# Seven-product loop of the last feed-forward block: weight sums on GpSimd, a new order on VectorE and ScalarE, the third block's norm begun earlier

**Profiler page.** One profiled execution on the slowest core, in us unless ns is written; L12 is line 12 of the kernel. 1 busy time (PEld: TensorE's weight loads), 2 busy tenths in 40 slices (PEclk: granted clock), 3 DMA queues, 4 the chain that ended last, 5 costly groups with the idle time before them and its releaser, 6 DMA issues.

```text
span 1917.6 us, 31976 instructions
## 1 busy us (share of the span) xinstructions
PE 1861.4 (97%) x12361; PEld 1829.6 (95%) x12361; DVE 1108.5 (58%) x1892; ACT 620.9 (32%) x1055; POOL 97.4 (5%) x156
## 2 busy tenths in 40 slices
PE   8999999999999999999999999979999999999998
PEld 8999999999999999999999999979899999899998
DVE  6523432343344347422788855877777777756555
ACT  5311221222022124243444533333333333333343
POOL 1000000000000024000000032000000000000001
PEclk9999999999999999999999999989999999999999
DMA  7102201220122012211113121222222222345454
GB/s 223 38 29 66 66 27 39 66 66 22 44 66 66 12 42 84 79 44 35 40 37 123 50 67 45 66 66 66 66 88 66 66 66 81 106 132 153 132 150 139
DMA packets 193114, 139.81 MB, mean 73 GB/s; under 512 B 7432, under 2 KB 182360, under 8 KB 193048
## 3 DMA queue, kind: packets, MB, share of 16 engines
q1 hardware_dynamic: 192960, 138.88, 24.4%
q10 hardware_dynamic: 88, 0.02, 0.0%
HBM read 129.96 MB, written 8.92 MB: 72 GB/s over the span
## 4 chain that ended last, share of the span: by engine, by line
PE 79%; DVE 14%; issue 4%; ACT 2%; DVEq 0%; DMA 0%; POOL 0%; ACTq 0%
PE bank L222 24%; PE bank L228 23%; PE bank L227 23%; DVE x L887 2%; DVE ffn_w_lo_more L295 2%; DVE t L872 1%; DVE t_work L867 1%; DVE ffn_hidden L987 1%; PE bank L226 1%; PE bank L224 1%; PE bank L219 1%; PE bank L220 1%; PE bank L221 1%; ACT w_hi L289 1%; DVE ffn_hidden_lo L1021 1%
## 5 line engine op out<-in xcount | busy, mean ns | idle before, releaser
L222 PE MATMUL bank<-in_hi,w_hi 128*128 128x352 f32 x1896 | 602.0, 317 | 5.2 <-DVE x L887 1.8
L227 PE MATMUL bank<-in_lo,w_hi 128*128 128x352 f32 x1896 | 594.0, 313 | 0.0
L228 PE MATMUL bank<-in_hi,w_lo 128*128 128x352 f32 x1896 | 594.0, 313 | 0.0
L222 PEld LDWEIGHTS bank<-in_hi,w_hi 128*128 128x128 f32 x1896 | 359.5, 190 | 8.8 <-issue 2.2
L227 PEld LDWEIGHTS bank<-in_lo,w_hi 128*128 128x128 f32 x1896 | 359.6, 190 | 1.2
L228 PEld LDWEIGHTS bank<-in_hi,w_lo 128*128 128x128 f32 x1896 | 359.5, 190 | 0.0
L222 PE MATMUL bank<-ffn_hidden_hi,ffn_w_hi_more 128*128 128x352 f32 x1056 | 334.5, 317 | 20.0 <-DVE x L887 13.8
L227 PE MATMUL bank<-ffn_hidden_lo,ffn_w_hi_more 128*128 128x352 f32 x924 | 288.8, 313 | 0.0
L228 PE MATMUL bank<-ffn_hidden_hi,ffn_w_lo_more 128*128 128x352 f32 x924 | 288.8, 313 | 0.0
L222 PEld LDWEIGHTS bank<-ffn_hidden_hi,ffn_w_hi_more 128*128 128x128 f32 x1056 | 199.4, 189 | 29.9 <-DVE x L887 20.6
L433 DVE TENSOR_TENSOR ffn_hidden<-ffn_silu,bank 128x352 f32<-128x352 f32 x66 | 34.4, 521 | 285.6 <-PE bank L228 254.2
(11 more groups left out here) (295 smaller groups left out, 2664.8 us busy)
## 6 DMA issues: line engine op xcount, KB each, us to landing
raw<-in_ffn_w_gate SPq DMA_DIRECT2D x66, 512.0 KB, 4.0
raw<-in_ffn_w_down SPq DMA_DIRECT2D x42, 512.0 KB, 4.0
raw<-in_ffn_w_up SPq DMA_DIRECT2D x33, 512.0 KB, 5.1
ffn_raw_more<-in_ffn_w_up SPq DMA_DIRECT2D x33, 512.0 KB, 5.5
ffn_raw_more<-in_ffn_w_down SPq DMA_DIRECT2D x24, 512.0 KB, 5.4
raw<-in_w_in SPq DMA_DIRECT2D x24, 512.0 KB, 4.0
x_parked<-x SPq DMA_DIRECT2D x3, 1408.0 KB, 5.6
x<-x_parked SPq DMA_DIRECT2D x3, 1408.0 KB, 10.7
```

Source lines behind the costliest of these rows:

```text
L222: pe.matmul(out, w_hi, in_hi, start=first, stop=False)
L227: pe.matmul(out, w_hi, in_lo, start=False, stop=False)
L228: return pe.matmul(out, w_lo, in_hi, start=False, stop=last)
```

**Timings so far.**

| | kernel before |
|---|---|
| median of 3 runs | 1918.4 us (1916.95 to 1918.76) |
| profiled execution: time, span | 1919.33 us, 1917.6 us |
| TensorE (PE) busy | 1861.4 us, 97% of the span |
| VectorE (DVE) busy | 1108.5 us, 58% |
| ScalarE (ACT) busy | 620.9 us, 32% |
| GpSimd (POOL) busy | 97.4 us, 5% |
| mean granted TensorE clock | 0.995 |

**Computes.**

```python
def _rmsnorm(x, g):
    y = x * lax.rsqrt(jnp.mean(x * x, axis=-1, keepdims=True) + EPS)
    return y * g

def _swiglu(x, w_gate, w_up, w_down):            # 1024 -> 2816 -> 1024
    return (jax.nn.silu(x @ w_gate) * (x @ w_up)) @ w_down

x = x + 0.5 * _swiglu(_rmsnorm(x, ffn1_norm), ffn1_w_gate, ffn1_w_up, ffn1_w_down)
x = x + mixer(_rmsnorm(x, mix_norm), ...)
x = x + 0.5 * _swiglu(_rmsnorm(x, ffn2_norm), ffn2_w_gate, ffn2_w_up, ffn2_w_down)
return _rmsnorm(x, final_norm)
```

**Modification.** GpSimd forms the weight sums of the loop (`t_make`), which VectorE formed before. The s3 input sums get buffers of their own (`S_THIRD`) and are formed with the others during the plain pairs; only their low halves are left behind the last plain round. In `seven`, VectorE's and ScalarE's operations stand in a new order: the splits of "up" move from among the residual additions to the head of the next pair (in the first pair behind `c12`), the splits of "down" and "gate" are spread between other operations, and the first addition stands ahead of `low(3)`. In the last pair the norm of block 2 begins behind the product s3 of up, and is interleaved with the rest. TensorE's and the DMA queue's programs are the same. The diff, cut to its core:

```diff
+    S_THIRD = [t[:, i, :] for t in sh.third for i in range(2)]
...
+        def t_make(w, i, kind, pair):                       # on GpSimd
...
+            pool.tensor_tensor(work, a, c, ALU.subtract).then_inc(q.t_made, 1)
+        for i in (0, 2, 1, 3):
+            t_make("gate", i, 0, PLAIN)
+        def seven(pair):
+            for i in (0, 2, 1, 3):
+                t_make("up", i, kind_index(pair, "up"), pair)
+        with pool.Fori(PLAIN, PAIRS_F - 1) as pair:
+            seven(pair)
+            for i in (0, 2, 1, 3):
+                t_make("gate", i, kind_index(pair, "up") + 1, pair + 1)
+        seven(PAIRS_F - 1)
...
# ScalarE, seven
             t_high("gate", 3, kg)
-            highs("down", pair, (s.down_done, pair * 16))
+            one_high("down", 0, pair, (s.down_done, pair * 16), DOWN_RAW)
             t_high("up", 0, ku)
+            one_high("down", 1, pair, (s.down_done, pair * 16), DOWN_RAW)
             t_high("up", 2, ku)
...
+            one_high("gate", 0, pair + 1, (q.product_done, kg * 7 + 7))
             first_copy("up", ku, hidden)
+            one_high("gate", 1, pair + 1, (q.product_done, kg * 7 + 7))
             t_high("up", 3, ku)
-            highs("gate", pair + 1, (q.product_done, kg * 7 + 7))
...
# VectorE, plain pairs
                 if (pair, b) == (1, 1):
-                    t_low(2, 0)
-                    t_low(1, 0)
-                    t_make("gate", 3, 0)
-                    third_sums()
+                    for k in range(HALF):
+                        s_low("s3", k, S_THIRD[k], 3 * HALF + k)
...
# VectorE, seven
+            if not first:
+                up_lows(pair)
             a16("gate", kg, silu_four)
             t_low(3, kg)
-            t_make("up", 0, ku)
-            t_make("up", 2, ku)
             weight_low(dve, sh, f, "down", 0, pair, DOWN_RAW)
-            weight_low(dve, sh, f, "down", 1, pair, DOWN_RAW)
             both22("gate", kg, silu_four)
             t_low(0, ku)
-            t_make("up", 1, ku)
+            weight_low(dve, sh, f, "down", 1, pair, DOWN_RAW)
             t_low(2, ku)
             c21("gate", kg, silu_four)
             t_low(1, ku)
-            t_make("up", 3, ku)
             c12("gate", kg, silu_four)
+            if first:
+                up_lows(pair)
+            weight_low(dve, sh, f, "gate", 0, pair + 1)
             a16("up", ku, hidden)
+            weight_low(dve, sh, f, "gate", 1, pair + 1)
             t_low(3, ku)
-            weight_low(dve, sh, f, "gate", 0, pair + 1)
-            weight_low(dve, sh, f, "gate", 1, pair + 1)
...
+            if last:
+                both22("up", ku, hidden)
+                hidden_make(0)
+                def between(k):          # hidden_make, low, c21, c12 and adds(range(14)) in parts
...
+                norm_split_dve(dve, sh, own_norm, gain, between, lambda: adds(range(14, 16)))
+                up_lows(pair + 1)
+            else:
...
+                c12("up", ku, hidden)
+                hidden_make(3)
+                t_low(1, ku + 1)
+                own_adds_done(pair * 16)
+                adds(range(1))
+                low(3)
+                adds(range(1, 4))
+                adds(range(4, 16))
...
-                adds(range(4))
-                weight_low(dve, sh, f, "up", 0, pair + 1)
-                adds(range(4, 6))
-                weight_low(dve, sh, f, "up", 1, pair + 1)
-                adds(range(6, 16))
```

More of the change, by code:

```diff
@@ L177, in norm_roots_dve, with norm_split_dve @@
     dve.wait_ge(sh.root_step, 2 * n + 2)
-def norm_split_dve(dve, sh, n, gain, also=None):
+def norm_split_dve(dve, sh, n, gain, also=None, before_last=None):
     def low(i):
@@ L198, in norm_split_dve @@
             low(i - 1)
+    if before_last is not None:
+        before_last()
     low(n * KT + KT - 1)
@@ L646, in last_ffn_phase @@
     S_TEMPS = (silu_four[:, 2, :], silu_four[:, 3, :], hidden[:, 2, :], hidden[:, 3, :])
+    S_THIRD = [t[:, i, :] for t in sh.third for i in range(2)]
     S_EARLY = (("s1", S_TEMPS[1]), ("s2", S_TEMPS[2]), ("s4", S_TEMPS[3]))
-    S_READY = [*(10 * k + at for k in range(HALF) for at in (3, 5, 7)), *(10 * HALF + 4 * k + 3 for k in range(HALF))]
-    S_EARLY_STEPS, S_STEPS = 10 * HALF, 14 * HALF
+    S_READY = [*(11 * k + at for k in range(HALF) for at in (3, 5, 8)), *(11 * k + 6 for k in range(HALF))]
+    S_EARLY_STEPS, S_STEPS = 11 * HALF, 12 * HALF
     def kind_index(pair, w):
@@ L688, in _ @@
         pair_loads(PAIRS_F - 1, 2 * PAIRS_F - 1, False, None, True)
-    @block.gpsimd
-    def _(pool):
-        tail.pool(pool)
     def t_parts(i):
@@ L696, in t_parts, with _ @@
         return sh.t_work[:, 1 if i == 2 else 0, :], hi, lo
+    @block.gpsimd
+    def _(pool):
+        def t_make(w, i, kind, pair):
+            w11, w21 = (sh.raw[SLOT[w, 0]][:, h * 512:(h + 1) * 512] for h in range(2))
+            w12, w22 = (sh.raw[SLOT[w, 1]][:, h * 512:(h + 1) * 512] for h in range(2))
+            work = t_parts(i)[0]
+            a, c = {0: (w12, w11), 1: (w22, work), 2: (w22, w12), 3: (w21, work)}[i]
+            if i == 0:
+                for j in range(2):
+                    pool.wait_ge(f.loaded[w][j], pair * 16 + (base * 16 + 16))
+            if i == 2:
+                pool.wait_ge(q.t_low, kind * 4 + (T_SPLIT[2] - 4)) if not (isinstance(kind, int) and kind == 0) else None
+            elif not (isinstance(kind, int) and kind == 0 and i == 0):
+                pool.wait_ge(q.t_low, kind * 4 + {0: 0, 1: T_SPLIT[0], 3: T_SPLIT[1]}[i])
+            pool.tensor_tensor(work, a, c, ALU.subtract).then_inc(q.t_made, 1)
[9 more added lines that the diff above has]
+        seven(PAIRS_F - 1)
+        tail.pool(pool)
     @block.scalar
@@ L724, in highs, with s_high @@
                 weight_high(act, sh, f, w, j, number, DOWN_RAW)
[L726 to L734, removed]
+        def s_high(n):
+            k, (name, temp) = (n // 3, S_EARLY[n % 3]) if n < 3 * HALF else (n - 3 * HALF, ("s3", S_THIRD[n - 3 * HALF]))
+            act.wait_ge(q.s_step, S_READY[n])
+            if name == "s3":
+                act.wait_ge(s.up_done, PLAIN * 4)
+            act.activation(inputs[name][k][0], temp, ACT.Copy).then_inc(q.s_high, 1)
         for pair in range(PLAIN):
@@ L742, in _ @@
                 hidden_act(step, 0, silu_four)
[L743 to L746, removed]
+                for n in {(1, 0): (6, 7), (1, 1): (11,)}.get((pair, b), ()):
+                    s_high(n)
                 if b:
@@ L750, in _ @@
                     weight_high(act, sh, f, "up", 0, pair + 1)
+                if (pair, b) == (1, 1):
+                    t_high("gate", 0, 0, True)
                 hidden_act(step, 1, silu_four)
@@ L755, in _ @@
                     weight_high(act, sh, f, "up", 1, pair + 1)
[L756 to L759, removed]
+                for n in {(0, 0): (0, 1, 2), (0, 1): (3, 4, 5), (1, 0): (8, 9, 10)}.get((pair, b), ()):
+                    s_high(n)
                 if (pair, b) == (1, 1):
-                    t_high("gate", 0, 0, True)
                     t_high("gate", 2, 0, True)
+                    for k in range(HALF):
+                        s_high(3 * HALF + k)
                     t_high("gate", 1, 0, True)
-                    s_highs(range(HALF), (("s3", hidden[:, 2, :]),), 12)
         def seven(pair, last):
@@ L790, in high, with one_high @@
                 act.activation(stored(h_hi[:, i, :]), by_parity(hidden[:, i, :]), ACT.Copy).then_inc(s.hidden_high, 1)
+            def one_high(w, j, number, before, slots=SLOT):
+                act.wait_ge(*before)
+                weight_high(act, sh, f, w, j, number, slots)
             first_copy("gate", kg, silu_four)
             t_high("gate", 3, kg)
-            highs("down", pair, (s.down_done, pair * 16))
+            one_high("down", 0, pair, (s.down_done, pair * 16), DOWN_RAW)
             t_high("up", 0, ku)
+            one_high("down", 1, pair, (s.down_done, pair * 16), DOWN_RAW)
             t_high("up", 2, ku)
@@ L801, in seven @@
             silu(3)
+            one_high("gate", 0, pair + 1, (q.product_done, kg * 7 + 7))
             first_copy("up", ku, hidden)
+            one_high("gate", 1, pair + 1, (q.product_done, kg * 7 + 7))
             t_high("up", 3, ku)
-            highs("gate", pair + 1, (q.product_done, kg * 7 + 7))
-            if not last:
+            if last:
+                act.wait_ge(q.product_done, ku * 7 + done_at["s3"])
+                def between(k):
+                    if k in (0, 1):
+                        high(k)
+                    if k == 2:
+                        high(2)
+                        high(3)
+                    if k == 3:
+                        highs("up", pair + 1, (q.product_done, ku * 7 + 7))
+                norm_split_act(act, sh, own_norm, between)
+            else:
                 t_high("gate", 0, ku + 1)
                 t_high("gate", 2, ku + 1)
[L808 to L811, removed]
+                high(0)
```

(174 more changed lines are left out.)

**Effect.** Run time went down by 1.7%.

The changed kernel takes 1885.1 us (median of 4 runs, 1882.87 to 1887.89) beside 1918.6 us of the kernel before: a ratio of 0.9827, 95% interval 0.9810 to 0.9844. The profiled execution took 1886.42 us with a span of 1884.6 us.

What follows compares the result with a forecast made beforehand. TensorE, busy 97% of the span, was taken to bound the kernel, so only its standstill could be won back: 14 + 4 + 9 + 2 = 29 us, giving 1889 us, between 1878 and 1904, with 0.88 for faster.

Steps and rivals of the forecast that it cites:

- Additions: TensorE's waits for VectorE's residual adds, 15.6 us: about 14 us should go once weight sums, `low(3)` and "up" splits move away.
- Block sums: TensorE's waits for VectorE's block sums, 12.6 us: about 4 us should go in the loop, the rest being the first pair's 7.8.
- Splits of "up": Two 1.22 us VectorE splits, named among the operations ahead of or between the residual adds that make them late.
- First pair: Loop's first pair: early s3 sums remove a 12.6 us loss, two "up" splits behind `c12` cost about 3, net 9 us.
- Hidden tile: TensorE's 2.8 us of waits for a hidden tile: some 2 us should go.
- GpSimd: GpSimd's weight sums: 1.5 us each for 512 columns; three dependent sums per half pair add about 2.5 us, which should fit.
- The strongest way to the other side: GpSimd sums take twice the estimate, holding TensorE 2 us in each of 18 half pairs, 36 us: 1925 us; slower 0.07.

**Why the prediction held in its total and missed in its terms.**

The prediction saw a kernel held by TensorE, whose only gain could be the time in which TensorE stands still, and put it at 29 us, for 1889 us. Measured are 1885.1 us, 33.5 us less than before. The main cause is the new order of operations, on VectorE above all: with the weight sums put back on VectorE and the rest kept, the kernel still took only 1887.9 us, so by the medians all but 2.8 us of the gain came without GpSimd. The largest part lies in seven alike pairs of the seven-product loop, which take 41.04 us each where they took 43.23, because the first residual addition and the block sums no longer stand behind splits and weight sums. With the weight sums back on VectorE such a pair took 41.46 us, so the order gave 12.4 of the 15.4 us gained there, and GpSimd's help on top of it 3.0 us. The rest is 8.8 us in the loop's first pair, 5.8 in its last, and 2.7 in the plain pairs ahead of it, which no run took apart. No run separates the new order on ScalarE from that on VectorE.

- Additions: about 14 of the 15.6 us in which TensorE waited for residual additions were expected to go. This term failed: 8.9 went and 6.7 stayed. Nearly all of the last pair's 4.3 us went, but of the 11.3 us of the eight other pairs 6.5 stayed. The prediction took VectorE's operations at the durations that they had alone. Beside a sum of GpSimd, one that reads two tensors of SBUF took longer: the low half of a hidden tile that stands behind the first addition took 1.39 us where it takes 0.52 alone, and held back the second addition. With GpSimd's last gate sum delayed past eight additions, that low half took 0.52 us again, 2.1 us of the waits were left, and the kernel took 1878.3 us.
- What a stop costs: the waits of the list were taken one for one. Taking away one stop listed with 0.57 us made a pair 0.82 us shorter (41.04 to 40.22), and adding one of 0.58 us made it 0.90 us longer. So a stop cost some 0.25 to 0.3 us beyond its row here. A row counts from the end of the matmul before, shown 0.31 us after its start, while unhindered matmuls started 0.149 us apart, and the matmul behind a stop came 0.1 us late as well.
- Block sums: about 4 us of their waits in the loop were expected to go, beside the first pair's 7.8 us. Of the 12.6 us listed all but 0.3 went, and for the reason above they were worth more than listed. Counted from start to start, the seven pairs gained 7.8 us at block sums, 4.5 at additions and 3.1 at the halves of hidden tiles. The misses lie on opposite sides: fewer additions' waits went than expected, and the short stops that went were worth more than their rows. The total came out near for that reason, which is luck.
- Splits of "up": they were called one cause of the late additions. With the splits back among the additions a pair took 41.94 us and the kernel 1893.7 us, so moving them was right once the first addition came early. In the kernel before they hardly counted: a middle pair's listed addition stop, 1.41 us, stood at the first addition, ahead of the splits, and behind the second split TensorE stood 0.12 us.
- First pair: a loss of 12.6 us, put down to forming the s3 sums (input sums for one of the seven products) while TensorE waited 3.0 and 7.8 us, was to be replaced by a stop of 3 us, net 9 us; the stage became 8.8 us shorter. With the s3 sums formed late again it took 6.8 us more, so most of this was read rightly, but the 3.0 us stop ended at 1262.23 us, before the first s3 operation began at 1262.82: there TensorE waited for a weight sum's low half behind residual additions and another low half. The new stop was 4.7 us, and the granted clock of the 15 us around its end was 0.77. With the two splits of "up" placed where VectorE idled, the stage took 4.3 us less.
- Hidden tile: 2 of 2.8 us were expected to go, 2.2 went.
- Last pair: it was counted among the additions. It became 5.8 us shorter, of which 2.6 us are the early norm (with the norm late again that stage took 44.74 us in place of 42.18).
- GpSimd: the estimate of 1.5 us for a sum stands against 1.28 us alone and 2.16 to 2.19 us in the two groups that overlap VectorE's splits. The strongest way to the other side had every sum take 3 us and hold TensorE through the chain of sums; no wait of TensorE names a weight sum after the change. Slower sums came, 18 of 72, but the price was paid by VectorE's operations beside GpSimd's.

**What to carry to other kernels.**

Where one engine bounds the kernel and stops briefly, look at what stands in program order ahead of the instruction that releases it; moving a few operations behind it gave more here (12.4 us over seven pairs) than taking eight sums of 0.69 us per pair off the engine (3.0 us, and 8.7 once the last sum was delayed past eight additions). Work handed to GpSimd isn't free for VectorE: place it beside VectorE operations that read PSUM, or where nothing is released soon after. Price one-off prologues by their whole stage, since a single stop of 4.7 us also cost the clock.

**What the runs showed of the hardware.**

VectorE and GpSimd held each other up in turn. In the changed kernel a GpSimd sum ran from 1388.89 to 1390.16 us; VectorE's split, begun at 1389.07, took 2.18 us where it took 1.22 alone, and the next GpSimd sum, begun at 1390.12, took 2.27 us where others took 1.28. Both ends fit, within 0.14 us, a wait for the other's whole instruction (1390.16 + 1.22 = 1391.38 for an end at 1391.25, 1391.25 + 1.28 = 1392.53 for one at 1392.39):

```profile
1389.07 2.18 DVE L297 TENSOR_TENSOR ffn_w_lo_more<-raw,ffn_w_hi_more 128x1024 fp32r<-128x1024 f32 x1 [0.26 <-ACT ffn_w_hi_more L291]
1391.17 1.16 DVE L1026 TENSOR_TENSOR silu_four<-bank,silu_four 128x352 f32<-128x352 f32 x2
```

```profile
1388.89 1.27 POOL L712 TENSOR_TENSOR t_work<-ffn_raw_more,raw 128x512 f32<-128x512 f32 x1 [16.04 <-DVE t L901]
1390.12 2.27 POOL L712 TENSOR_TENSOR t_work<-ffn_raw_more 128x512 f32<-128x512 f32 x1
```

The block sums of the second line, which read one operand from PSUM, took their usual time beside GpSimd. The Trainium skill, page "SBUF — State Buffer", section "Who interferes with whom", states that a VectorE instruction with two SBUF inputs contends with a GpSimd instruction that reads SBUF and that one with at most one SBUF input, outside the 2-port performance modes, does not; these rows agree.

Not every stop brought the granted clock down: it was 0.77 in the stretch with the end of the 4.7 us stop (0.89 behind the same stop with the norm late), while a stop of 2.2 us that ended 7 us earlier left it at 1.00. In the kernel before it was 0.90 over the 15 us from 1250 us, which held a stop of 3.0 us.
